# Gated linear projections as three products of split weights and tokens

### Which function is being tuned?

```python
def gla_log_gate(z, w, bias):
    return to_heads(jax.nn.log_sigmoid((z @ w + bias).astype(F32)) / GLA_GATE_NORMALIZER, GLA_HEADS)

def gla_inputs(parts, w_f, w_b, b_f, b_b):
    q = to_heads(parts[6], GLA_HEADS)
    k = to_heads(parts[7], GLA_HEADS)
    v = to_heads(parts[8], GLA_HEADS)
    lr = parts[10]         
    g_f = gla_log_gate(lr[..., :GLA_GATE_RANK], w_f, b_f)
    g_b = gla_log_gate(lr[..., GLA_GATE_RANK:], w_b, b_b)
    return (q, k, v), ((g_f,), (g_b,))

def step(s, xs_n):
    intra_n, qg_n, kd_n, v_n, gl_n = xs_n
    o_n = intra_n + jnp.einsum('bhck,bhkv->bhcv', qg_n, s)
    s = s * gl_n[..., :, None] + jnp.einsum('bhck,bhcv->bhkv', kd_n, v_n)
    return s, o_n
```

### What does the change do?

- Every projection of the gated linear heads becomes three fp32r products: rounded weights by rounded tokens, rounded weights by the tokens' rest, the weights' rest by rounded tokens. `hT_hi` and `hT_lo` stay in memory through the stage; `hT` is added up in the last gated linear head, its latent tokens alone.
- ScalarE rounds the weights in units of 256 columns (three units a head, two instructions each, two buffers); GpSimd makes the rests, VectorE that of the first unit.
- The low-rank gate inputs are computed in the last gated delta head, from rounded tokens and rests in turn, still plain fp32; their weights and those of gated linear head 0 are loaded in the gated delta stage. The short first block of `gla` is gone.
- The ring of late modulation weights has three places of 0.5 MB in place of three of 1 MB, and buffers of the decays share memory (`e1`, `e2` with `z`, `e4` with `lns`; the squares go to a PSUM bank).

```diff
+        with nc.sbuf_tensor("lw0", [P, KT, 6 * P], F32) as self.head0:
+            pass
...
             def gates_sp(sp):
+                sp.wait_ge(ba_sum, 1)
+                sp.dma_start(wba[:, :, :], w_in[0, :, COL_LR:COL_LR + 32].rearrange("(k p) n -> p k n", p=P)).then_inc(lr_in, 16)
+                sp.dma_start(wg[0:16, :], a["gla_gate_w_f"][0]).then_inc(lr_in, 16)
+                sp.dma_start(wg[32:48, :], a["gla_gate_w_b"][0]).then_inc(lr_in, 16)
...
+                sp.wait_ge(z_mm, H)
+                load_head0(sp, w_in, first.head0, head0_in)
+                sp.wait_ge(rows_stored, 16 * (H - 2))
...
+                    if s == H - 1:
+                        pe.wait_ge(lr_in, 48)
+                        for k in range(KT):
+                            pe.matmul(ps[4][quarter(k % 4), :], wba[:, k, :], hT_hi[:, k, :].bitcast(F32), start=(k < 4), stop=False)
+                        for k in range(KT):
+                            ins = pe.matmul(ps[4][quarter(k % 4), :], wba[:, k, :], hT_lo[:, k, :].bitcast(F32), start=False, stop=(k >= 4))
+                        ins.then_inc(lr_sum, 1)
...
+                        pe.wait_ge(lr_sb, 1)
+                        for d in range(2):
+                            pe.matmul(ps[5 + d][32 * d:32 * d + 16, :], con[:, K_QUAD + d * 16:K_QUAD + (d + 1) * 16], part[:, :],
+                                      start=True, stop=True).then_inc(lr_mm, 1)
...
-                            if s == H - 1:
-                                dve.wait_ge(z_mm, H)
-                                for k in ((lv,) if lv < LEVELS - 1 else range(lv, KT)):
-                                    dve.tensor_tensor(hT[:, k, :], hT_lo[:, k, :], hT_hi[:, k, :], ALU.add)
...
+                        dve.wait_ge(lr_sum, 1)
+                        dve.tensor_copy(part[:, :], ps[4][:, :]).then_inc(lr_sb, 1)
...
+                            dve.wait_ge(lr_mm, d + 1)
+                            dve.tensor_copy(lrT[32 * d:32 * d + 16, :], ps[5 + d][32 * d:32 * d + 16, :])
...
+def load_head0(sp, w_in, w, head0_in):
+    for at0, width, col in ((0, P, COL_GQ), (P, P, COL_GK), (2 * P, 2 * P, COL_GV), (4 * P, 2 * P, COL_RB)):
+        sp.dma_start(w[:, :, at0:at0 + width], w_in[0, :, col:col + width].rearrange("(k p) n -> p k n", p=P)).then_inc(head0_in, 16)
...
+        w_hi = sb("lw_hi", [P, 2, KT, 2 * P], FR)
...
-        mod_ring = sb("mod_ring", [P, 3, KT // 2, 512])
+        loaded = [head0_in, ctx.enter_context(nc.semaphore("gla_w1"))]
+        mod_ring = sb("mod_ring", [P, 3, 2, 512])
...
-        with stage(nc, "lr_w lr_sum lr_sb lr_mm lr_v") as (block, w_ready, lr_sum, lr_sb, mm, on_dve):
-            @block.sync
-            def _(sp):
-                sp.dma_start(wlr[:, :, :], w_in[0, :, COL_LR:COL_LR + 32].rearrange("(k p) n -> p k n", p=P)).then_inc(w_ready, 16)
-                sp.dma_start(wg[:, 0, :], a["gla_gate_w_f"][0]).then_inc(w_ready, 16)
-                sp.dma_start(wg[:, 1, :], a["gla_gate_w_b"][0]).then_inc(w_ready, 16)
-                load_head(sp, 0)
-
-            @block.tensor
-            def _(pe):
-                pe.wait_ge(w_ready, 48)
-                for k in range(KT):
-                    ins = pe.matmul(ps[2][k % 4 * Q:(k % 4 + 1) * Q, :], wlr[:, k, :], hT[:, k, :], start=(k < 4), stop=(k >= 4))
-                ins.then_inc(lr_sum, 1)
-                pe.wait_ge(lr_sb, 1)
-                for d in range(2):
-                    pe.matmul(ps[d][0:16, :], con[:, K_QUAD + d * 16:K_QUAD + (d + 1) * 16], part, start=True, stop=True).then_inc(mm, 1)
-
-            @block.vector
-            def _(dve):
-                dve.memset(att[:, :, :, :], 0.0)
-                dve.memset(keep[:, :], 1.0).then_inc(on_dve, 1)
-                dve.wait_ge(on_dve, 1)
-                dve.memset(keep[:, :].rearrange("p (c i) -> p c i", i=C)[:, :, 0:1], 0.0)
-                dve.wait_ge(lr_sum, 1)
-                dve.tensor_copy(part, ps[2][:, :]).then_inc(lr_sb, 1)
-                for d in range(2):
-                    dve.wait_ge(mm, d + 1)
-                    dve.tensor_copy(lrT[:, d, :], ps[d][0:16, :])
...
-                late(3, 4, 5)
+                late(*range(3, 11))
                 for h in range(GLA_H - 2):
                     sp.wait_ge(rb_mm, 2 * h + 2)
                     load_head(sp, h + 2)
-                    late(*range(6 + 4 * h, 10 + 4 * h))
-                late(14, 15)
+                    late(*range(11 + 8 * h, 19 + 8 * h))
+                late(*range(27, 32))
...
+                def split_in(u, k):
+                    if k % 4 == 0:
+                        pe.wait_ge(hi_a, 2 * u + k // 4 + 1)
+                        if u == 0:
+                            pe.wait_ge(lo_v, k // 4 + 1)
+                        else:
+                            pe.wait_ge(lo_p, 2 * (u - 1) + k // 4 + 1)
+
+                def columns(out, h, j, at0, lo):
+                    u = 3 * h + j
+                    for k in range(KT):
+                        split_in(u, k)
+                        hi, rest = w_hi[:, u % 2, k, at0:at0 + P], wh_lo[h % 2][:, k, j * DV + at0:j * DV + at0 + P]
+                        pe.matmul(out, hi, hT_hi[:, k, lo:], start=(k == 0), stop=False)
+                        pe.matmul(out, hi, hT_lo[:, k, lo:], start=False, stop=False)
+                        ins = pe.matmul(out, rest, hT_hi[:, k, lo:], start=False, stop=(k == KT - 1))
+                    return ins
...
+                        columns(ps[6][:, 0:LAT], h, 0, 0, CTX).then_inc(q_mm, 1)
...
+                        columns(ps[7][:, :], h, 0, P, 0).then_inc(k_mm, 1)
...
+                        u, out = 3 * h + 1, ps[6 + t // 2][:, t % 2 * DV:(t % 2 + 1) * DV]
                         for k in range(KT):
-                            ins = pe.matmul(ps[6 + t // 2][:, t % 2 * DV:(t % 2 + 1) * DV], hT[:, k, t * P:(t + 1) * P],
-                                            w[:, k, 2 * P:4 * P], start=(k == 0), stop=(k == KT - 1))
+                            split_in(u, k)
+                            hi, rest = w_hi[:, u % 2, k, :], wh_lo[h % 2][:, k, DV:2 * DV]
+                            pe.matmul(out, hT_hi[:, k, t * P:(t + 1) * P], hi, start=(k == 0), stop=False)
+                            pe.matmul(out, hT_hi[:, k, t * P:(t + 1) * P], rest, start=False, stop=False)
+                            ins = pe.matmul(out, hT_lo[:, k, t * P:(t + 1) * P], hi, start=False, stop=(k == KT - 1))
...
+                        columns(ps[6 + e][:, 0:LAT], h, 2, e * P, CTX).then_inc(rb_mm, 1)
...
+                for f in range(2):
+                    dve.wait_ge(hi_a, f + 1)
+                    dve.tensor_tensor(w0_lo[:, 4 * f:4 * f + 4, 0:DV], wh[0][:, 4 * f:4 * f + 4, 0:DV],
+                                      w_hi[:, 0, 4 * f:4 * f + 4, :].bitcast(F32), ALU.subtract).then_inc(lo_v, 1)
+                dve.memset(att[:, :, :, :], 0.0)
+                dve.memset(keep[:, :], 1.0).then_inc(kept, 1)
+                dve.wait_ge(kept, 1)
+                dve.memset(keep[:, :].rearrange("p (c i) -> p c i", i=C)[:, :, 0:1], 0.0)
...
-                        elif i == 1:
+                        if h + 1 == GLA_H:
+                            if i == 0:
+                                dve.wait_ge(rb_mm, 2 * GLA_H)
+                            dve.tensor_tensor(hT[:, i, CTX:], hT_lo[:, i, CTX:].bitcast(F32), hT_hi[:, i, CTX:].bitcast(F32), ALU.add)
...
+                def round_up(u):
+                    h, j = u // 3, u % 3
+                    if j == 0:
+                        act.wait_ge(loaded[h % 2], 64 * (h // 2 + 1))
+                        if h:
+                            act.wait_ge(v_mm, 2 * h)
+                    elif j == 1:
+                        if h:
+                            act.wait_ge(rb_mm, 2 * h)
+                    else:
+                        act.wait_ge(k_mm, h + 1)
+                    for f in range(2):
+                        act.activation(w_hi[:, u % 2, 4 * f:4 * f + 4, :], wh[h % 2][:, 4 * f:4 * f + 4, j * DV:(j + 1) * DV],
+                                       ACT.Copy).then_inc(hi_a, 1)
+
+                round_up(0)
+                round_up(1)
...
+                    round_up(3 * h + 2)
...
+                        round_up(3 * h + 3)
...
+                        round_up(3 * h + 4)
...
+            @block.gpsimd
+            def _(pool):
+                for u in range(1, 3 * GLA_H):
+                    for f in range(2):
+                        ks, cols = slice(4 * f, 4 * f + 4), slice(u % 3 * DV, (u % 3 + 1) * DV)
+                        pool.wait_ge(hi_a, 2 * u + f + 1)
+                        pool.tensor_tensor(wh_lo[u // 3 % 2][:, ks, cols], wh[u // 3 % 2][:, ks, cols],
+                                           w_hi[:, u % 2, ks, :].bitcast(F32), ALU.subtract).then_inc(lo_p, 1)
```

(106 more changed lines are left out.)

8 lines of the change are left out of this document (4 added, 4 removed).

### What does the profiler show before the change?

The page is one execution under the profiler, slowest core; times in us unless marked ns, Lnnn a source line. Parts: engine busy times, 40 slices in busy tenths (PEclk is TensorE's granted clock), DMA queues, the critical chain, the costliest instruction groups (busy, mean ns, idle before and its releaser), DMA issues. The chain is left out here.

```text
span 2686.5 us, 43025 instructions
## 1 busy us (share of the span) xinstructions
PE 2447.9 (91%) x17372; PEld 1687.3 (63%) x17373; DVE 1240.1 (46%) x2862; ACT 880.0 (33%) x1912; POOL 162.4 (6%) x177
## 2 busy tenths in 40 slices
PE   6999998899898999998999999969788999988998
PEld 4787776566795343333333333328678999867998
DVE  4666666688563111111111111036666665666574
ACT  4645544222451111111111111124244454425453
POOL 0444351000000000000000000000000000000000
PEclk8999998899898999999999999989888999978998
DMA  6221110841469999999999999957123555313553
GB/s 222 72 64 50 50 34 2 257 137 47 146 186 393 416 416 417 416 415 417 416 417 415 416 417 416 416 214 215 48 66 120 173 175 154 111 30 119 173 183 110
DMA packets 221905, 601.81 MB, mean 224 GB/s; under 512 B 26146, under 2 KB 82697, under 8 KB 187913
## 3 DMA queue, kind: packets, MB, share of 16 engines
q1 hardware_dynamic: 220620, 598.58, 60.7%
q10 hardware_dynamic: 1085, 0.45, 0.1%
HBM read 594.57 MB, written 4.39 MB: 223 GB/s over the span
## 5 line engine op out<-in xcount | busy, mean ns | idle before, releaser
L2546 PE MATMUL banks<-moe_raw,moe_xs 128*64 128x512 f32 x2048 | 473.8, 601 | 27.9 <-DMA moe_raw<-in_w_gu 26.7
L3009 PE MATMUL banks<-xs_r,w_hi 128*128 128x272 f32 (+1 forms) x1408 | 408.5, 290 | 23.1 <-DVE w_raw_r L3477 14.5
L3013 PE MATMUL banks<-xs_r,w_raw_r 128*128 128x272 f32 (+1 forms) x1408 | 406.8, 289 | 0.0
L3010 PE MATMUL banks<-xs_r,w_hi 128*128 128x272 f32 (+1 forms) x1408 | 405.1, 288 | 0.0
L2546 PEld LDWEIGHTS banks<-moe_raw,moe_xs 128*64 128x64 f32 x2048 | 134.9, 137 | 297.2 <-issue 225.8
L3293 ACT ACTIVATE w_hi<-w_raw 128x512 fp32r<-128x512 f32 (+1 forms) x416 | 252.0, 618 | 203.8 <-PE banks L3013 164.0
L2494 DVE TENSOR_TENSOR gu<-banks,vec 128x512 f32<-128x512 f32 x64 | 44.3, 692 | 594.5 <-PE banks L2576 594.4
L3477 DVE TENSOR_TENSOR w_raw_r<-w_raw,w_hi 128x512 fp32r<-128x512 f32 (+1 forms) x416 | 268.1, 677 | 69.8 <-ACT w_hi L3293 65.4
L3009 PEld LDWEIGHTS banks<-xs_r,w_hi 128*128 128x128 f32 x1408 | 268.5, 191 | 27.3 <-issue 24.9
L3013 PEld LDWEIGHTS banks<-xs_r,w_raw_r 128*128 128x128 f32 x1408 | 268.5, 191 | 2.2
L3010 PEld LDWEIGHTS banks<-xs_r,w_hi 128*128 128x128 f32 x1408 | 268.8, 191 | 0.2
(11 more groups left out here) (512 smaller groups left out, 4037.2 us busy)
## 6 DMA issues: line engine op xcount, KB each, us to landing
moe_raw<-in_w_gu SPq DMA_DIRECT2D x256, 1024.0 KB, 21.1
moe_raw<-in_w_down SPq DMA_DIRECT2D x128, 1024.0 KB, 25.4
w_raw<-in_w_ff SPq DMA_DIRECT2D x256, 256.0 KB, 3.0
w_raw<-in_w_in SPq DMA_DIRECT2D x112, 256.0 KB, 2.7
gdn_w<-in_w_in SPq DMA_DIRECT2D x32, 512.0 KB, 3.9
mod_ring<-in_w_mod SPq DMA_DIRECT2D x16, 1024.0 KB, 6.0
ring_mod<-in_w_mod SPq DMA_DIRECT2D x8, 1024.0 KB, 18.4
wh<-in_w_in SPq DMA_DIRECT2D x8, 1024.0 KB, 9.7
```

Of the source, the lines that this page charges most:

```text
L2546: ins = pe.matmul(out if ph == "d" else out.rearrange("p (j x) -> p j x", x=P), x[:, k, :], w[:, c * 512:(c + 1) * 512] if ph == "d" else ...
L3009: pe.matmul(bank, w_hi, x[:, 0, 0:n_cols], start=first, stop=False)
L3010: pe.matmul(bank, w_hi, x[:, 1, 0:n_cols], start=False, stop=False)
L3013: ins = pe.matmul(bank, w_lo, x[:, 0, 0:n_cols], start=False, stop=last)
```

### How fast was the old version?

| | us |
|---|---|
| time, median of 3 runs | 2680.29 |
| the profiled execution's own time | 2688.33 |
| its span | 2686.5 |
| TensorE busy (matmuls) | 2447.9 (91%) |
| VectorE busy | 1240.1 (46%) |
| ScalarE busy | 880.0 (33%) |
| GpSimd busy | 162.4 (6%) |

### What was predicted before the run?

The prediction took TensorE to bound the gated linear stage, with VectorE close behind. Its terms, 16 us from TensorE's products plus 5 at the front less 3 for ring and token sums, gave 18 us: 2662 us, range 2645 to 2677.

### What happened to the run time?

Change in run time: +1.0%.

The changed kernel took 2713.59 us, the median of 4 runs (2712.12 to 2715.13), beside 2684.22 us of the kernel before (4 runs): a ratio of 1.0103, 95% interval 1.0085 to 1.0121. It is slower by about 1%, 29 us between the medians. Its profiled execution took 2712.31 us, with a span of 2710.5.

What follows compares the result with a forecast made beforehand.

Steps and rivals of the forecast that it cites:

- GpSimd's 22 subtractions: Gated linear stage: making the weights' rests, estimated at 2.6 us each, 56 us in all, hides behind two buffers of rounded weights.
- The strongest other way: VectorE and GpSimd slow each other, VectorE waits for modulation weights, heads grow by 5 us: about 2695 us; slower had 0.08.
- VectorE's free fifth: Gated linear stage: VectorE, at 81% of some 170 us, needs 138 us and its gaps, so only 16 us are taken.
- TensorE's saving: Gated linear stage: three split products replace each plain fp32 one, 29 us off TensorE, of which 16 us are taken.
- The front: Gated linear stage's start: 12.7 us of low-rank stage go, about 4 us twice are given back, net 5 us gained.
- The smaller ring: Late modulation weights: their smaller ring, with head loads ahead of it in the queue, costs perhaps 2 us.
- 16 + 5 - 3: Whole gain, 18 us: 16 from TensorE's products, 5 at the stage's start, less 3 for modulation weights' ring and token sums.

### Why was the prediction wrong?

**The main cause.** The prediction put the time at 2662 us; it was 2713.6. It said that GpSimd's 22 subtractions, 56 us in all, hide behind two buffers of rounded weights. Their length was right (56.3 us in the stage) and nobody waited for them, but a VectorE instruction that works from SBUF to SBUF and comes up while one runs stands still until it ends: 15 of 56 accumulations took 2.5 to 2.9 us in place of 0.75, each ending 0.55 us after a subtraction. VectorE lost 37.0 us so, and TensorE waited for what stood behind it. With GpSimd's subtractions left out, and TensorE's work kept at the same amount, the kernel took 2669.2 us, 44 us less; with such subtractions put into the kernel before, for nobody, it took 2717.1, 33 us more. That is the step that failed: the subtractions' cost was put at nothing, since it was asked only in the waits for their results.

The Trainium skill has this rule, in SBUF — State Buffer, section SBUF: two separate sides: VectorE and GpSimd share one pair of ports, an exclusive lock which, between a GpSimd instruction that reads SBUF and a VectorE instruction with two SBUF inputs or in a mode that takes both ports, the loser waits out for the whole instruction. The trace agrees: an accumulation with both inputs in SBUF rose from 752 ns to up to 2879, beside subtractions of 2344 to 3161 ns; VectorE's update of the state, which has one input in PSUM, kept its 475 ns (466 and 469) even where it lay wholly inside one.

**The strongest other way** was named as VectorE and GpSimd slowing each other, with 2695 us, about 5 us for each head, and the chance of slower was put at 0.08. The mechanism was named rightly, without a reason for its size, and its size and its chance were off: VectorE lost 37.0 us, some 9 us for each head, and the stage grew by 37.6. The gated linear stage of the kernel before could not show it, since GpSimd did nothing there. But the same trace shows it in the gated delta stage, where GpSimd works, in VectorE's subtractions that make the rests of that stage's weights (shortest, median, longest):

```profile
L713 DVE TENSOR_TENSOR gdn_w_r<-gdn_w,gdn_w_hi x32: 1173/1222/2068, 45.5 to 388.1; 128x1024 fp32r<-128x1024 f32 x32
```

Twelve of the 32 took 1.50 to 2.07 us, and each of these ends 1.08 us after an instruction of GpSimd. Their mean is 1443 ns, so they lost some 7 us. The same kind of instruction that was to go to GpSimd was being held by GpSimd already, and a look at its longest time would have shown it.

**VectorE's free fifth.** The prediction counted VectorE at 81% of some 170 us; over the whole stage of the kernel before it was 160 us busy in 204 (78%). It took the rest as room. In the kernel before with subtractions added for nobody, VectorE grew by 34.2 us and the stage by 31.7. A held instruction isn't spread over the idle time: a sum of eight took 13.5 us in place of 6, and TensorE waited 8.77 us for what stood behind it.

**TensorE's saving** (29 us, of which 16 were taken). The pace was right: within the stage products of 256 columns started 118 ns apart where the granted clock was full. But TensorE's busy time in the stage fell by 5.3 us only (194.7 to 189.4), at a granted clock of 0.85 in place of 0.95, which the prediction left out; the longest stretch at half clock (521.0 to 534.7 us) begins within TensorE's wait of 8.8 us. With the subtractions left out the clock was 0.90 and the busy time 178.4 us, 16.4 less than before. Of the 42.9 us by which the stage is longer with them, 31.8 are TensorE's idle time and 11.1 its busy time for the same products, so a part of their cost seems to come by way of the clock. No run changed the clock alone, so this part isn't shown.

**The front** (a net gain of 5 us was forecast). The last gated delta head ended 1.5 us later, not 4; the gap from there to the first gate product fell from 16.0 to 3.3 us; and from that product to the first projection there are now 5.3 us in place of 2.0. The first projection starts 7.8 us earlier (480.28 in place of 488.09), a little more than forecast, in one execution of each; in that of the kernel without GpSimd's subtractions it was 3.8 us.

**The smaller ring** (2 us). VectorE waited 6.4 us for it; with the weights loaded only once the stage was 8.2 us shorter, in one run in which the accumulations were also held for less. Undersized by up to 6 us.

**The sum without GpSimd.** 16 + 5 - 3 = 18 us were forecast. The kernel without GpSimd's subtractions was 14.7 us faster than the one before (2669.2 beside 2683.9), so the other terms together were near the mark. Singly they were less so: in its trace the stage, from the first projection on, took 193.7 us in place of 202.4, 8.6 less and not the 13 that 16 - 3 gives. Part of the good sum is luck.

**Handing the rests to an engine that seemed free was worse than not.** With all of them on VectorE, the busier engine, the kernel took 2682.4 us, 31 us less than with GpSimd. VectorE needs 1.22 us for one; GpSimd takes 2.6 and costs VectorE 1.7 (37.0 / 22). That difference is 10 us in all. In the traces the stage was 21.9 us shorter: 13.5 us of VectorE's busy time and 8.4 us of its idle time, whose causes weren't separated.

### What carries over to other kernels?

Before work goes to GpSimd, look at what VectorE does in the same stretch: count its instructions between SBUF and SBUF, and reckon a large part of GpSimd's busy time (here 37.0 of 56.7 us) as lost to VectorE, unless those instructions read PSUM. If VectorE would need less for the work than it would lose, leave it there. A free fifth of an engine that works in bursts ahead of a wait is no room. And look at an instruction's shortest and longest time and not at the mean alone, since a held one shows in the longest; any stage in which both engines already work will do for this.

### What did the runs show of the hardware?

- One GpSimd subtraction of 128x1024 fp32 took 2.34 to 3.16 us in the changed kernel, and an accumulation of VectorE held through most of one 2.5 to 2.9 us in place of 0.75. The held time is written down as VectorE's busy time: its share rose from 46% to 47% of the span while it did hardly more.
- Instructions with one input in SBUF and the output there were held too: the product that opens each sum (128x512, a tile times one factor for each partition) took up to 2.23 us in place of 0.48.
- It seems to go the other way as well: the subtraction of 3.16 us, the longest, began at 509.81 us, within a VectorE product of two inputs in SBUF, and the next such product, at 510.31, took its usual 0.42 us. That GpSimd waited there is read from this one place and not tested.
- The holding needs no tie between the two: in the kernel before with subtractions added, GpSimd read and wrote tiles that VectorE didn't use in the stage.
- Of the instructions with an operand in PSUM that lay wholly under a subtraction none was longer than usual: copies of 0.68 us, additions of 0.74 us, state updates of 0.47 us.
- The kernel without the subtractions varied by 19 us over 10 runs (2660.73 to 2679.97), the changed one by 3 us over 4, so a difference of some 10 us in one execution, as with the modulation weights loaded once, is not a finding.
